# Weight blocks of two steps read together: a fused attention and feed-forward layer on eight cores

### What does this kernel compute?

```python
h = rms_norm(x, g_mix)
z = h @ w_in                      # (256 x 2048) @ (2048 x 15424), fp32
gq, gk, gv, gr, glr, nq, nkv, ngate, mgate = split(z)
o_gla = gla_mixer(gq, gk, gv, gr, glr, ...)          # gated linear attention, 4 heads
o_nsa = nsa_mixer(nq, nkv, ngate, w_ck1, w_cv1, ...) # selected, windowed and compressed attention
gate_a, gate_b = split(sigmoid(mgate))
x = x + (gate_a * (o_gla @ w_proj_gla) + gate_b * (o_nsa @ w_proj_nsa)) @ w_out
h = rms_norm(x, g_ffn)
x = x + (silu(h @ w_ffn_gate) * (h @ w_ffn_up)) @ w_ffn_down
out = rms_norm(x, g_final)
```

### What was edited?

From step 6 on, the own blocks of an odd step are put behind those of the next even step, so that they stand in groups of up to 8 behind steps 6, 8, 10, ... 30; the kv block of an odd step is then followed by its helper, if it has one, and by the kv block of the even step. The last step keeps its 3. The cmp blocks stand two by two behind steps 20, 22, 24 and 26. The blocks in the stream are put in the same order. The numbers of own blocks in steps 4 to 31 go

from 3 4 3 4 4 3 4 4 3 4 3 4 4 3 4 4 2 2 2 2 2 2 2 2 3 3 3 3

to 3 0 7 0 8 0 7 0 7 0 7 0 8 0 7 0 6 0 4 0 4 0 4 0 5 0 6 3.

`after_unit` follows the same function: where ScalarE and VectorE store a finished unit, that is one step later for nq1, mga0, mga1 and mgb0.

```diff
@@ own_of_step
-    return range(ahead(s), ahead(s + 1))
+    def groups(i):
+        return ahead(i if i < 6 or i % 2 or i == STEPS else i - 1)
+
+    return range(groups(s), groups(s + 1))
+
+
+def cmp_of_step(s):
+    n = s - CMP_FROM
+    return (n, n + 1) if n % 2 == 0 and 0 <= n < CMP_BLOCKS else ()
@@ stream_order
-        if CMP_FROM <= s < CMP_FROM + CMP_BLOCKS:
-            order.append(("cmp", s - CMP_FROM))
+        order += [("cmp", c) for c in cmp_of_step(s)]
@@ the loop over the steps, TensorE
-                if CMP_FROM <= s < CMP_FROM + CMP_BLOCKS:
-                    cmp_block(s - CMP_FROM)
+                for c in cmp_of_step(s):
+                    cmp_block(c)
```

### What did one profiled run look like?

The page is one execution under the profiler, slowest core; times in us unless marked ns, Lnnn a source line. Parts: engine busy times, 40 slices in busy tenths (PEclk is TensorE's granted clock), DMA queues, the critical chain, the costliest instruction groups (busy, mean ns, idle before and its releaser), DMA issues.

```text
span 844.6 us, 9538 instructions; the slowest of 8 cores (766.9 to 844.6 us)
## 1 busy us (share of the span) xinstructions
PE 761.2 (90%) x4156; PEld 392.9 (47%) x4156; DVE 202.5 (24%) x309; ACT 144.3 (17%) x213; POOL 243.6 (29%) x235
## 2 busy tenths in 40 slices
PE   5899999999999999999999999997877777877875
PEld 4776756666766665656344433332222223422221
DVE  5653572421353232331333210100000000000001
ACT  4532452121121132321242100200000000000000
POOL 6723443423224333442211122222122122112100
PEclk9999999999999999999999999999999999999998
DMA  7999999988869999999999999999999999999993
GB/s 210 421 421 414 367 382 372 401 357 315 336 262 375 394 365 386 398 427 426 431 428 424 365 400 428 430 433 431 428 430 434 431 428 430 431 431 428 431 431 158
DMA packets 34468, 331.29 MB, mean 392 GB/s; under 512 B 4085, under 2 KB 4213, under 8 KB 5754
## 3 DMA queue, kind: packets, MB, share of 16 engines
q0 software_dynamic: 31824, 321.93, 92.4%
q1 hardware_dynamic: 2458, 7.70, 2.6%
q10 hardware_dynamic: 144, 1.05, 0.5%
HBM read 330.13 MB, written 0.52 MB: 391 GB/s over the span
## 4 chain that ended last, share of the span: by engine, by line
PE 63%; DMA 34%; issue 1%; ACT 1%; DVE 1%; SPq 0%; DVEq 0%; POOLq 0%; ACTq 0%
PE bank L588 33%; DMA double<-wpairs,row_index 32%; PE bank L618 15%; PE bank L610 5%; PE bank L722 2%; PE bank L633 2%; DMA ring<-wstream,row_index 1%; PE bank L760 1%; PE bank L785 1%; DMA row_index<-rows 1%; PE bank L532 1%; PE bank L770 1%; PE bank L708 0%; PE bank L782 0%; PE bank L680 0%
## 5 line engine op out<-in xcount | busy, mean ns | idle before, releaser
L474 POOL DMA_INDIRECT ring<-wstream,row_index x135 | 146.3, 1084 | 234.7 <-PE bank L618 128.3
L588 PE MATMUL bank<-double,f_T 128*64 128x512 f32 (+1 forms) x768 | 160.4, 562 | 35.8 <-DMA double<-wpairs,row_index 35.8
L494 POOL DMA_INDIRECT double<-wpairs,row_index x86 | 85.4, 993 | 317.1 <-PE bank L588 249.2
L588 PE MATMUL bank<-ring,h_own_T 128*64 128x512 f32 x576 | 128.7, 596 | 0.0
L618 PE MATMUL bank<-h_hi,w_hi 128*128 128x256 f32 x384 | 112.5, 293 | 9.2 <-DVE ring_lo L1279 9.2
L588 PEld LDWEIGHTS bank<-double,f_T 128*64 128x64 f32 x768 | 53.8, 136 | 137.8 <-issue 89.6
L1279 DVE TENSOR_TENSOR ring_lo<-ring,w_hi 128x1024 fp32r<-128x1024 f32 x64 | 77.9, 1224 | 156.0 <-ACT w_hi L972 153.0
L618 PE MATMUL bank<-h_lo,w_hi 128*128 128x256 f32 x384 | 109.8, 286 | 0.0
L618 PE MATMUL bank<-h_hi,ring_lo 128*128 128x256 f32 x384 | 109.6, 285 | 0.0
L972 ACT ACTIVATE w_hi<-ring 128x1024 fp32r<-128x1024 f32 x64 | 67.3, 1056 | 238.2 <-PE bank L618 182.6
L588 PE MATMUL bank<-double,act_T 128*64 128x512 f32 x352 | 80.6, 599 | 25.4 <-DMA double<-wpairs,row_index 25.4
(11 more groups left out here) (182 smaller groups left out, 557.2 us busy)
## 6 DMA issues: line engine op xcount, KB each, us to landing
ring<-wstream,row_index POOLq DMA_INDIRECT x135, 9.6
x_T<-x_rows SPq DMA_DIRECT2D x4, 512.0 KB, 7.0
h_tok<-x_all SPq DMA_DIRECT2D x2, 1024.0 KB, 13.0
double<-wpairs,row_index POOLq DMA_INDIRECT x86, 38.7
ring<-wstream ACTq DMA_DIRECT2D x1, 1024.0 KB, 8.3
h_own_T<-own_rows SPq DMA_DIRECT2D x1, 512.0 KB, 13.7
ws<-wsmall SPq DMA_DIRECT2D x1, 512.0 KB, 18.4
w_gate_sb<-w_gate SPq DMA_DIRECT2D x1, 512.0 KB, 22.2
```

What stands on the lines that cost most here:

```text
L474: nc.gpsimd.indirect_dma_start(ring[PLACES[n][0]][:, :], None, stream_rows, bass.IndirectOffsetOnAxis(ap=row_index[:, 0:1], axis=0), eleme ...
L494: nc.gpsimd.indirect_dma_start(double[d][:, :], None, pair_rows, bass.IndirectOffsetOnAxis(ap=row_index[:, 0:1], axis=0), element_offset=m ...
L588: end = nc.tensor.matmul(acc_of(name)[j * T:(j + 1) * T, 0:width], stationary(name, k, j), w[:, i * width:(i + 1) * width], start=k == 0 a ...
```

### How fast was the old version?

| | |
|---|---|
| time, 3 runs | 844.52, 847.52 and 887.21 us, median 847.52 us |
| the profiled execution | 846.43 us, its span on the slowest core 844.6 us |
| spans of cores 1, 3, 5, 7 | 840.7, 844.6, 841.9, 842.1 us |
| spans of cores 0, 2, 4, 6 | 766.9, 768.1, 767.7, 767.6 us |
| TensorE busy (slowest core) | 761.2 us, 90% |
| bytes moved by DMA | 331.29 MB, mean 392 GB/s |
| chain that ended last | 63% TensorE, 34% DMA |

### Faster or slower?

The edit cost 0.58% of the run time.

The changed kernel took 850.51 us (median of 12 runs) against 845.57 us for the kernel before in 12 runs beside it: ratio 1.0058, 95% interval 1.004 to 1.0076. It is slower by about 5 us, well within 2%. A few executions near 900 us stand in both series; the ratio leaves them out.

The account below looks back on a forecast made before the run. TensorE was taken to bound the kernel up to about 410 us and the stream behind 540 us. Savings of 1.8 and 1.0 us, about 3 us off 846.4 us, gave 844 us, between 838 and 852 us.

Parts of the forecast that it names:

- a change over 2%: Whole kernel: chances of 0.02 for faster by over 2%, 0.95 for within 2%, 0.03 for slower by over 2%.
- Where TensorE bounds the kernel: Up to about 410 us TensorE bounds it, behind 540 us the stream; TensorE's gain still reaches the end.
- The sum of what is saved: On TensorE: 1.8 us from groups of own blocks and 1.0 us from kv blocks, about 3 us off 846.4 us.
- 13 groups of own blocks: On TensorE: 13 of 28 groups go, each about 0.14 us beside its blocks, 1.8 us together.
- some five kv blocks: On TensorE: kv blocks behind a helper take 5.74 us instead of 5.95 us; some five steps save 1.0 us together.
- the split against its cover: Between adjacent kv blocks: half a block, 2.9 us, covers copy and subtraction, 2.3 us without signals, in most steps.
- will be in the way: At the split, in some steps: other work of VectorE or ScalarE gets in the way; no size given.
- the stream is not asked for blocks sooner: In the stream: blocks are not requested sooner, since own blocks only move later, by one kv block.
- The strongest way to the other side: At the split: late by 0.5 us in each half of 13 doubled steps, 13 us, giving 856 us.

### Why was the prediction wrong?

The forecast was 844 us, about 3 us off the profiled time of before, 846.4 us; measured were 850.5 us against 845.6 us, 5 us slower. It held a change over 2% to be unlikely, and that came true, and its range of 838 to 852 us held the time. The direction was wrong, and that the range held the time does not mend it: two losses and a gain happened to come out within it.

**Where TensorE bounds the kernel.** It was said that up to about 410 us TensorE sets the pace, and that what it gains or loses there reaches the end, though the stream bounds the end. That held in both directions. With the two waits described below taken away all working cores ended 2 to 5 us sooner than in the kernel before; with the first of them put into the kernel before alone, all ended 4 to 6 us later.

**The sum of what is saved.** It was said: 13 groups of own blocks at 0.14 us and some five kv blocks at 0.2 us, 3 us together. With both waits taken out, by moving ScalarE's logarithms behind the next split and by opening four ring slots later, the kernel took 842.6 us against 845.9 us, 3.3 us less. On TensorE the stretch from step 5 to step 31 took 340.7 us against 343.3 us on every core, with a new wait of 1.3 us in it, so 4.0 us were there to save. The groups gave 1.9 us (1.8 us forecast) and the kv blocks 0.9 us (1.0 us forecast). What was left out are 1.1 us from the helpers, the small pieces of attention work: behind a kv block one took 3.45 us and behind own blocks 3.65 us. The two terms were sound and the sum a little small.

**The step that failed: the split against its cover, "I expect this to hold in most steps".** The split of a kv block into its upper and lower part, 2.3 us by ScalarE and VectorE, was held to fit into half the kv block ahead of it, 2.9 us, because two kv blocks ran in a row without a gap in the kernel before (those were steps 3 and 4, not 1 and 2 as the prediction has it). In nearly all pairs it did fit. It failed in two places, and on the slowest core each cost more than the whole gain. That other work "will be in the way" in some steps was said, but no time was put on it in the sum. The prediction compared the durations of the split's two instructions and did not follow what stands ahead of them in ScalarE's queue, nor when their signal to start comes. These two waits are the cause of the measured outcome: 10.4 us on core 7 against 4.0 us saved. The kernel without them is faster than before (842.6 against 845.9 us).

- *Step 8, all cores, 5.0 us on core 7.* In ScalarE's program the logarithms of the decays stand between the splits of steps 7 and 8: two table loads of 1.28 us and two passes of 1.91 us, from 87.45 to 93.88 us. The split of step 8 could have begun at 89.6 us, when half of step 7 was done, and began at 93.8 us. TensorE stood idle for 3.3 us, and step 8 then took 7.47 us instead of 5.74 us, most of it by a granted clock of 0.5 behind the idle time: the one core that kept its full clock took 5.99 us. In the kernel before ScalarE's copies for step 8 ran as late, from 96.2 to 98.2 us on core 7, but 7 us of own blocks stood between and TensorE needed them at 102.5 us. Moving only the own blocks of step 7 behind step 8 in the kernel before made it slower by 0.6%, every core by 4 to 6 us; moving only the logarithms behind the split in the changed kernel took the wait away, left 1.3 us before step 10, and brought the working cores 1 and 3 from 844.6 to about 839.8 us. The Trainium skill, page "ScalarE: Activation LUTs", section "What ACT_TABLE_LOAD costs", gives about 1283 ns for one load; the trace's 1.28 us agrees.
- *Step 28, cores 4 to 7 only, up to 3.7 us of idle TensorE and 7.34 us for the block.* The signal that half of step 27 is done, for which ScalarE waits with the split of step 28, came up to 3.9 us late, during a run of 7 gathers that GpSimd issued one each 1.26 us; on core 7 the granted clock was 0.5 for a while behind this wait too. The new order made that run, since four extra ring slots now come free almost together. With these slots opened later and TensorE's order left as it is, no signal was late, steps 27 and 28 ran in one piece of 11.0 us, and the ratio fell from 1.0058 to 1.0022. So in the new order the run of gathers is a cause. It is not enough by itself: in the kernel before, a run of 11 gathers, almost as dense, made signals late by at most 1.7 us and cost nothing (ratio to the time before 1.000). What in TensorE's order makes it worse, and how the gathers hold a signal up, stays open. The sentence of the prediction that the stream is not asked for blocks sooner missed this: the times at which slots are taken moved too. It was not quite true either, since four of the cmp blocks now come one step sooner; no wait of TensorE for data came of that.

Neither wait explains the time alone. As a ratio to the time before, the changed kernel stood at 1.0051 with the first removed (1.0096 for the changed kernel in the same series), held by cores 5 and 7; with the second removed it was at 1.0022; with both removed it was at 0.996.

**The strongest way to the other side.** It was named as the split coming late, 0.5 us in each half of 13 steps, 856 us. The mechanism was right and its shape wrong: not a little everywhere, but all in two steps. On core 7 they cost 3.3 us idle and 1.7 us of slower work at step 8, 3.7 and 1.7 us at step 28, 10.4 us in all; less the 4.0 us to save that is 6.4 us. The stretch from step 5 to step 31 was indeed 6.4 us longer there (349.7 against 343.3 us), and core 7 ended 5.1 us later (847.2 against 842.1 us).

### What carries over to other kernels?

When two stages are moved next to each other, don't compare average durations with average gaps: go through the program of the engine that prepares the data step by step and see what it must finish between the two signals, above all rare long work such as table loads. An order that hides a preparation behind other work has a value that no idle time shows until it is gone. When the order of a stream is changed, list the times at which its buffers come free as well, and spread those that fall together.

### What did the runs show of the hardware?

- After the 3.3 us of idle TensorE before step 8 the granted clock was 0.5 (1.2 GHz) for a while on seven of eight cores, and step 8 took 7.47 us on the slowest. Core 0 had the same idle time, kept its full clock and took 5.99 us (its chain below). Over the four traces with this wait the clock fell on 28 of 32 cores and step 8 took 7.3 to 8.7 us there; on the other four it took 5.99 us.

```profile
94.34 5.99 PE bank L625 x48
```

  The Trainium skill, page "TensorE: Matmul & The Clock Gate", Part 1, says that the throttled state, 1.2 GHz, is the default and that activity releases it to 2.4 GHz; the granted clock is 0.5 or 1.0 in every record of these traces.
- TensorE's signals came late by up to 3.9 us (core 7 of the changed kernel) and 5.1 us (core 4, with the logarithms moved), while the engines that wait for them stood idle. Signals more than 2 us late were seen in the three traces of the new order with its run of 7 gathers, smaller delays in two more (1.7 us and 0.7 us), and none in the other three. All were on cores 4 to 7, with and without data moved by the gathers, and none on cores 0 to 3, though they issue the same gathers. Why one half of the chip only, and by which path, stays open.
- What stands before a block costs TensorE little but regularly. A kv block took 5.95 us behind own or cmp blocks and 5.74 us behind a helper, a helper 3.65 us behind own blocks and 3.45 us behind a kv block, and a group of own blocks about 0.15 us beside its blocks (148.3 us for 27 groups, 146.3 us for the same blocks in 14). Why is not shown.
